# Low parts of the projection weights moved from GpSimd to VectorE, and the values' projection done in full fp32

**Trace summary.** How to read it: one execution, slowest core, us unless ns; L and a number is a source line. 1 busy time by engine, 2 the same in 40 slices (tenths; PEclk the granted TensorE clock), 3 DMA queues, 4 the chain that set the end, 5 groups by cost and what they waited for, 6 DMA issues and landing times.

```text
span 1423.5 us, 15745 instructions
## 1 busy us (share of the span) xinstructions
PE 1033.5 (73%) x6508; PEld 614.8 (43%) x6508; DVE 403.0 (28%) x587; ACT 277.0 (19%) x426; POOL 253.0 (18%) x105
## 2 busy tenths in 40 slices
PE   7789888888997867865865865685596586668553
PEld 6678877777785513411421431241142143124211
DVE  5565666566645202000300300200030030011006
ACT  4254554545533100000100100000010010000002
POOL 3555554554733120000000000000000000000002
PEclk8899998999998888978978988898897888879876
DMA  9453444524956799999999999999999999999992
GB/s 287 101 139 88 115 118 119 146 93 152 365 186 282 282 421 421 421 421 421 422 422 422 422 422 422 422 422 422 422 422 422 422 422 423 422 422 422 422 422 107
DMA packets 133875, 467.07 MB, mean 328 GB/s; under 512 B 5072, under 2 KB 72656, under 8 KB 84176
## 3 DMA queue, kind: packets, MB, share of 16 engines
q1 hardware_dynamic: 132976, 466.51, 83.4%
q10 hardware_dynamic: 864, 0.06, 0.0%
HBM read 464.45 MB, written 2.10 MB: 328 GB/s over the span
## 4 chain that ended last, share of the span: by engine, by line
DMA 48%; PE 34%; DVE 11%; issue 4%; SPq 2%; ACT 1%; DVEq 0%; ACTq 0%; POOL 0%
DMA attention<-in_w_exp_down 16%; DMA ring<-in_w_exp_down 14%; DMA ring<-in_w_exp_up 13%; PE bank L1328 6%; PE bank L1373 6%; DMA attention<-in_w_exp_gate 4%; PE bank L1313 3%; PE bank L1117 3%; DVE attention L842 3%; PE bank L1118 2%; PE bank L1119 2%; DVE small L801 2%; PE bank L1146 2%; PE bank L1148 2%; PE bank L1147 2%
## 5 line engine op out<-in xcount | busy, mean ns | idle before, releaser
L1328 PE MATMUL bank<-ring,ot_arena 128*32 128x512 f32 x1536 | 236.5, 772 | 148.7 <-DMA ring<-in_w_exp_up 120.4
L1373 PE MATMUL bank<-ring,xt_arena 128*32 128x512 f32 x768 | 130.8, 843 | 110.5 <-DMA ring<-in_w_exp_down 110.5
L1328 PEld LDWEIGHTS bank<-ring,ot_arena 128*32 128x32 f32 x1536 | 61.6, 137 | 313.9 <-issue 313.8
L486 POOL TENSOR_TENSOR ring_r<-ring,ring_r 128x2048 fp32r<-128x2048 f32 x36 | 166.6, 4641 | 69.3 <-ACT ring_r L552 69.3
L528 POOL TENSOR_TENSOR small<-small,cst 128x2 f32<-128x2 f32 x2 | 1.4, 714 | 924.6 <-DVE small L902 924.6
L1117 PE MATMUL bank<-hx_r,ring_r 128*128 128x256 f32 x512 | 152.8, 298 | 7.9 <-issue 7.9
L1118 PE MATMUL bank<-ln_gb_r,ring_r 128*128 128x256 f32 x512 | 148.9, 291 | 0.0
L1119 PE MATMUL bank<-hx_r,ring_r 128*128 128x256 f32 x512 | 148.4, 290 | 0.0
L1373 PEld LDWEIGHTS bank<-ring,xt_arena 128*32 128x32 f32 x768 | 36.2, 146 | 204.9 <-issue 204.9
L1313 PEld LDWEIGHTS bank<-ot_arena,hx 128*128 128x128 f32 x512 | 114.1, 311 | 19.6 <-issue 18.7
L1313 PE MATMUL bank<-ot_arena,hx 128*128 128x128 f32 x512 | 116.6, 386 | 2.7 <-DVE hx L330 2.7
(11 more groups left out here) (195 smaller groups left out, 1315.3 us busy)
## 6 DMA issues: line engine op xcount, KB each, us to landing
ring<-in_w_exp_up SPq DMA_DIRECT2D x62, 2048.0 KB, 29.3
ring<-in_w_exp_down SPq DMA_DIRECT2D x48, 2048.0 KB, 29.5
ring<-in_w_exp_gate SPq DMA_DIRECT2D x34, 2048.0 KB, 30.5
ring<-in_w_in SPq DMA_DIRECT2D x32, 1024.0 KB, 9.0
attention<-in_w_exp_gate SPq DMA_DIRECT2D x15, 2048.0 KB, 26.1
ln_gb<-in_w_exp_gate SPq DMA_DIRECT2D x15, 2048.0 KB, 21.7
ring<-in_w_out SPq DMA_DIRECT2D x16, 1024.0 KB, 5.1
ln_gb<-in_w_exp_down SPq DMA_DIRECT2D x8, 2048.0 KB, 30.9
```

Of the source, the lines that this page charges most:

```text
L486: pool.tensor_tensor(w_lo(4 * u + c), ring[:, 4 * u + c, :], w_hi(c), ALU.subtract).then_inc(lo_ready[c], 1)
L1328: last = mm(to, xg[:, k, cols], w[u // 2][:, u % 2, DE * kk:DE * kk + DE], start=(k == 0), stop=(k == KD - 1))
L1373: last = mm(to, hid_t[:, j, cols], w[u // 2][:, u % 2, 512 * c:512 * c + 512], start=(j == 0), stop=(j == FT - 1))
```

**Timings so far.**

- median of 3 runs: 1424.94 us (1424.17 to 1426.01)
- profiled execution, time and span: 1425.23 us, span 1423.5 us
- PE busy: 1033.5 us (73%)
- DVE busy: 403.0 us (28%)
- ACT busy: 277.0 us (19%)
- POOL busy: 253.0 us (18%), of which L486 (low parts) 36 of 4641 ns
- chain that ended last: DMA 48%, PE 34%, DVE 11%
- PE idle before L1117: 7.9 us in all

**Computes.**

```python
proj = jnp.einsum('bsd,dc->bsc', h, w_in[l])              # 2048 -> 3*1024 + 1024 + 2*128 columns
q_a, k_a, v_a, q_b, k_b, v_b = jnp.split(proj, IN_SPLITS, axis=-1)
o_a = stick_breaking_attention(q_a, k_a, v_a)             # 16 heads of 64
o_b = sliding_window_sink_attention(q_b, k_b, v_b, rel_bias, sinks)
mixed = jnp.concatenate([_rmsnorm(o_a, ...), _rmsnorm(o_b, ...)], axis=-1)
h = _layernorm(DEEPNORM_ALPHA * h + jnp.einsum('bsc,cd->bsd', mixed, w_out[l]), ...)
moe = hierarchical_moe(h, ...)                            # 32 experts, all their weights are read
h = _layernorm(DEEPNORM_ALPHA * h + moe, ...)
```

**Change tried.** GpSimd makes no low parts any more; VectorE makes all of them: in each pair those of chunks 0 and 1 after the softmax weights, that of chunk 2 after the exponents, and in the output projection all twelve later ones. Chunk 3 (v_a) of a pair is no longer split: TensorE multiplies it in full fp32 by the unrounded x, 16 matmuls where there were 48. ScalarE makes no high part of it either, and its high part of chunk 2 now stands ahead of the copy of the values.

```diff
@@ -269,7 +269,7 @@
         mix_mm, mix_a, mix_b, mix_stats = sem("mix_mm"), sem("mix_a"), sem("mix_b"), sem("mix_stats")
         ln_pow, parts_ready = sem("ln_pow"), sem("parts_ready")
         o_hi_ready, o_lo_ready = sem("o_hi_ready"), sem("o_lo_ready")
-        out_hi_ready, out_lo_pool, out_lo_dve = sem("out_hi_ready"), sem("out_lo_pool"), sem("out_lo_dve")
+        out_hi_ready, out_lo = sem("out_hi_ready"), sem("out_lo")
         ln_step, ln_stat, y_init = sem("ln_step"), sem("ln_stat"), sem("y_init")
 
         normed = [sem(f"normed{n}") for n in range(2)]
@@ -480,11 +480,6 @@
             for ahead in (sq_done, sq_b, sq_a):
                 pool.sem_inc(ahead, AHEAD)
 
-            def low_parts(n, u, c):
-
-                pool.wait_ge(hi_ready[c], n + 1)
-                pool.tensor_tensor(w_lo(4 * u + c), ring[:, 4 * u + c, :], w_hi(c), ALU.subtract).then_inc(lo_ready[c], 1)
-
             def square(s, which, raw_ready, done):
 
                 pool.wait_ge(raw_ready, s + 1 + AHEAD)
@@ -493,35 +488,12 @@
                 pool.wait_ge(done, s + 1 + AHEAD)
                 pool.tensor_tensor(sq_acc[:, which, :], sq_acc[:, which, :], squares[:, :], ALU.add).then_inc(sq_done, 1)
 
-            def pair(s, u, last):
-
-                low_parts(s + 1, 1 - u, 0)
-                low_parts(s + 1, 1 - u, 1)
+            with pool.Fori(0, PAIRS) as s:
                 square(s, 1, ob_raw, sq_b)
-                if last:
-                    square(s, 0, oa_raw, sq_a)
-                low_parts(s + 1, 1 - u, 2)
-                low_parts(s + 1, 1 - u, 3)
-                if not last:
-                    square(s, 0, oa_raw, sq_a)
-
-            for c in range(4):
-                low_parts(0, 0, c)
-            with pool.Fori(0, PAIRS // 2 - 1) as i:
-                for u in range(2):
-                    pair(2 * i + u, u, False)
-            for u in range(2):
-                pair(PAIRS - 2 + u, u, u == 1)
-
-            def out_low_parts(n):
-                pool.wait_ge(out_hi_ready, n - 3)
-                pool.tensor_tensor(w_lo(n % 8), ring[:, n % 8, :], w_hi(n), ALU.subtract).then_inc(out_lo_pool, 1)
-
+                square(s, 0, oa_raw, sq_a)
 
             pool.wait_ge(rms_step, 1)
             pool.tensor_tensor(rms, rms, cst[:, C_MH:C_MH + 4], ALU.pow).then_inc(rms_ready, 1)
-            for n in range(4, 16, 2):
-                out_low_parts(n)
 
             def ln_power(ln):
                 pool.wait_ge(ln_step, 3 * ln + 3)
@@ -577,7 +549,7 @@
                 act.wait_ge(chunk_in[4 * u + c], 8 * n + (16 - 8 * u))
                 copy(w_hi(c), ring[:, 4 * u + c, :]).then_inc(hi_ready[c], 1)
 
-            for c in range(4):
+            for c in range(3):
                 high_parts(0, 0, c)
 
             act.wait_ge(kb_mm, 1)
@@ -626,14 +598,14 @@
                 for e in range(2):
                     act.wait_ge(exp_abs, 2 * s + e + 1)
                     act.activation(zbuf[:, e, :], zbuf[:, e, :], ACT.Ln, bias=1.0).then_inc(log_ready, 1)
+                if not last:
+                    high_parts(s + 1, 1 - u, 2)
+                act.wait_ge(vt_mm, s + 1)
+                copy(vt_sb[:, :], bank[7][:, 0:T]).then_inc(vt_ready, 1)
                 if last:
                     act.wait_ge(ot_ready, 2 * (PAIRS - 1) + AHEAD)
                     for g in range(2):
                         o_high_parts(g)
-                else:
-                    high_parts(s + 1, 1 - u, 2)
-                act.wait_ge(vt_mm, s + 1)
-                copy(vt_sb[:, :], bank[7][:, 0:T]).then_inc(vt_ready, 1)
                 act.wait_ge(ob_mm, s + 1)
                 act.wait_ge(sq_b, s + AHEAD)
                 act.wait_ge(ot_ready, 2 * s + AHEAD)
@@ -646,7 +618,6 @@
                     act.wait_ge(expo_ready, 4 * s + 2 * e + 2)
                     act.activation(zbuf[:, e, :], zbuf[:, e, :], ACT.Exp).then_inc(a_ready, 1)
                 if not last:
-                    high_parts(s + 1, 1 - u, 3)
                     scale_qb(s + 1)
                 act.wait_ge(oa_mm, s + 1)
                 act.wait_ge(sq_a, s + AHEAD)
@@ -780,12 +751,20 @@
             for ahead in (expo_raw, ot_ready):
                 dve.sem_inc(ahead, AHEAD)
 
+            def low_parts(n, u, c):
+
+                dve.wait_ge(hi_ready[c], n + 1 if c < 3 else 1)
+                dve.tensor_tensor(w_lo(4 * u + c), ring[:, 4 * u + c, :], w_hi(c), ALU.subtract).then_inc(lo_ready[c], 1)
+
+            for c in range(3):
+                low_parts(0, 0, c)
+
             def o_low_parts(g):
                 dve.wait_ge(o_hi_ready, g + 1)
                 dve.tensor_tensor(o_lo[:, 2 * g:2 * g + 2, :], oT[:, 2 * g:2 * g + 2, :], o_hi[:, 2 * g:2 * g + 2, :],
                                   ALU.subtract).then_inc(o_lo_ready, 1)
 
-            def pair(s, last):
+            def pair(s, u, last):
                 for e in range(2):
                     dve.wait_ge(logits_mm, 2 * s + e + 1)
                     dve.tensor_tensor(logits_b[:, e, 0:P], bank[3 + e][:, 0:P],
@@ -810,6 +789,8 @@
                                       ALU.mult).then_inc(probs_ready, 1)
                     dve.tensor_scalar(probs_b[:, e, P + HD:ZW], probs_b[:, e, P + HD:ZW], sums[:, e, 1:2], None,
                                       ALU.mult).then_inc(probs_ready, 1)
+                low_parts(s + 1, 1 - u, 0)
+                low_parts(s + 1, 1 - u, 1)
                 for e in range(2):
                     sp_e = softp[:, ZW * e:ZW * e + ZW]
                     dve.wait_ge(log_ready, 2 * s + e + 1)
@@ -843,19 +824,26 @@
                                           ALU.min).then_inc(expo_ready, 1)
                 if last:
                     o_low_parts(2)
+                else:
+                    low_parts(s + 1, 1 - u, 2)
                 gain(0, oa_raw)
 
-            with dve.Fori(0, PAIRS - 1) as s:
-                pair(s, False)
-            pair(PAIRS - 1, True)
-
-
-            for g in range(3, 8):
+            with dve.Fori(0, PAIRS // 2 - 1) as i:
+                for u in range(2):
+                    pair(2 * i + u, u, False)
+            for u in range(2):
+                pair(PAIRS - 2 + u, u, u == 1)
+
+
+            o_low_parts(3)
+            low_parts(PAIRS, 0, 2)
+            for g in range(4, 8):
                 o_low_parts(g)
+            low_parts(PAIRS, 0, 3)
 
             def out_low_parts(n):
                 dve.wait_ge(out_hi_ready, n - 3)
-                dve.tensor_tensor(w_lo(n % 8), ring[:, n % 8, :], w_hi(n), ALU.subtract).then_inc(out_lo_dve, 1)
+                dve.tensor_tensor(w_lo(n % 8), ring[:, n % 8, :], w_hi(n), ALU.subtract).then_inc(out_lo, 1)
 
 
             dve.wait_ge(ss_mm, 1)
@@ -875,14 +863,12 @@
             dve.reduce_sum(part_g, w_r.rearrange("p k c -> p c k"), AX.X).then_inc(parts_ready, 1)
             dve.reduce_sum(part_b, w_r_b.rearrange("p k c -> p c k"), AX.X).then_inc(parts_ready, 1)
             dve.wait_ge(rms_ready, 1)
-            out_low_parts(5)
+            out_low_parts(4)
             for dc in range(4):
                 dve.wait_ge(x_scaled, dc + 1)
                 b0 = 4 * (1 - dc % 2)
                 for which, done in ((0, mix_a), (1, mix_b)):
                     dve.wait_ge(mix_mm, 4 * dc + 2 * which + 2)
-                    if 4 * dc + 2 * which + 7 < 16:
-                        out_low_parts(4 * dc + 2 * which + 7)
                     if which:
                         dve.wait_ge(mix_a, 2 * dc + 2)
                     for a in range(TA):
@@ -890,6 +876,10 @@
                         dve.scalar_tensor_tensor(part, bank[b0 + 2 * which + a][:, :],
                                                  rms[:, 2 * which + a:2 * which + a + 1], part,
                                                  ALU.mult, ALU.add).then_inc(done, 1)
+                    if dc < 3:
+                        for n in (5, 6) if which == 0 else (7, 8):
+                            if 4 * dc + n < 16:
+                                out_low_parts(4 * dc + n)
                 dve.wait_ge(mix_b, 2 * dc + 2)
                 for a in range(TA):
                     dve.bn_stats(stats[:, a, dc, :], hx[:, a, 512 * dc:512 * dc + 512]).then_inc(mix_stats, 1)
@@ -1119,6 +1109,14 @@
                     last = mm(to[:, 0:T], lo[:, k, :], x_hi[:, k, :], start=False, stop=(k == KD - 1))
                 last.then_inc(done, 1)
 
+            def project_values(s, u, to, done):
+
+                pe.wait_ge(chunk_in[4 * u + 3], 8 * s + (16 - 8 * u))
+                w = ring[:, 4 * u + 3, :].rearrange("p (k c) -> p k c", c=P)
+                for k in range(KD):
+                    last = mm(to[:, 0:T], w[:, k, :], xT[:, k, :], start=(k == 0), stop=(k == KD - 1))
+                last.then_inc(done, 1)
+
             def mix(n, c):
 
                 dc, g = divmod(n, 4)
@@ -1133,9 +1131,9 @@
                     if dc >= 2 and g == 0:
                         pe.wait_ge(mix_b, 2 * (dc - 1))
```

(6 more changed lines are left out.)

**After the run.** Change in run time: -4.8%.

The median after the change is 1355.8 us (1354.9 to 1357.08), against 1425.33 us of the kernel before in the same rounds: a ratio of 0.9517, 95% interval 0.9506 to 0.9528. That is 69.5 us less.

A forecast was written before the change was run, and what follows sets the result against it. TensorE was taken to set the attention pace, loads to bound the experts; 4.2 + 2.3 + 1.3 - 1.3 = 6.5 us a pair, 52 for eight, plus 3 at the start, give 55 us less: 1370 us, range 1358 to 1388.

The forecast's parts named there:

- GpSimd holds up VectorE's negated maximum: Attention pairs: VectorE's negated maximum of two columns takes 3.31 us because GpSimd's 4.52 us low part holds it up.
- TensorE's wait for the softmax weights: Attention pairs: with GpSimd out of the way, TensorE's 4.25 us wait goes, about 4.2 us a pair.
- Half clock behind that wait: Attention pairs, after the first gap: 5 us at half clock with 4.55 us of work; full clock saves 2.3 us.
- The second gap: Attention pairs, ahead of the stick-breaking output: TensorE idles 1.3 us, of the same kind as the first gap.
- Full fp32 costs 1.3 us a pair: Values' projection in each pair: 16 full fp32 matmuls take 7.1 us against 5.8 for 48, 1.3 us more.
- VectorE has room for three low parts of 2.3 us: Attention pairs: VectorE's three new low parts, 2.3 us each, fall where it waits for ScalarE or TensorE.
- Eight pairs, 52 us: Attention stage: a gain of 6.5 us a pair, 52 us for eight pairs.
- The start, 3 us: Kernel start, low parts of x beside GpSimd's work: another 3 us gained out of 7.9 us of idle time.
- The output projection stays: Output projection after the pairs: bound by TensorE, so its time does not change.
- The gain passes through the experts whole: Experts: bound by loads that start relative to the output projection's end, so the whole 55 us gain passes through.
- The rival: Attention pairs: TensorE waited for GpSimd's low parts themselves, and the change took away that dependence; no chance given.

**Why the prediction was right in its mechanism and wrong in its time.**

The main cause of the 69.5 us is that GpSimd makes no long subtractions any more. Two operands of 128x2048 took it 4.6 us, and while one ran, VectorE's instructions of some kinds stood still; TensorE waited for them, and then ran at half clock for a while. With needless subtractions of the same length and place given back to GpSimd, and all else of the change kept, the kernel took 1434.5 us instead of 1355.8: 78.7 us more, for results that nobody reads. With all low parts on VectorE, but the values still made of three products, it took 1346.5 us, 77.7 us less than the 1424.2 us of the kernel before in that comparison. So the move off GpSimd gains some 78 us, and the full fp32 projection, the other half of the change, gives back 9.3 of them. The new order of ScalarE's copies was kept in both kernels; what it does by itself was not measured.

Step by step, as the prediction had it:

- GpSimd holds up VectorE's negated maximum, 3.31 us for two columns: right. After the change it takes 0.23 us. Of the 16 in the kernel before 15 took 3.2 to 3.6 us, and each of them ended 0.02 to 0.03 us after one of GpSimd's subtractions; with the needless work they did so again. The Trainium skill, page "SBUF — State Buffer", section "Who interferes with whom", has VectorE's second port pair shared with GpSimd: a VectorE instruction in a two-port mode, or one with two inputs in SBUF against a GpSimd instruction that reads SBUF, needs it, whoever issues first has it for the whole instruction, and the other "fully blocks"; a reduce never contends. The trace agrees: GpSimd's subtraction started first, the 3.13 and 3.43 us end with it and not by their own size, while reduces at the same time took their normal 0.29 and 0.34 us. Which mode the negated maximum ran in, no run shows.
- TensorE's wait for the softmax weights, 4.2 us a pair, goes whole: right; the transposes after the change start with no wait. In the first pair it was only 1.1 us.
- Half clock behind that wait, 2.3 us a pair: right in kind, and too small. When VectorE alone was made to delay the softmax weights, with GpSimd idle, a wait of 2.62 us was followed by 5.9 us at a clock of 0.50, and a pair grew by 5.6 us on average. So a wait alone lowers the clock. The 2.3 us are those of one of the shortest pairs; over the six full periods it was 3.0 us on average (below).
- The second gap, 1.3 us ahead of the stick-breaking output, of the same kind: right; none is left in a pair after the change. TensorE waits there for ScalarE's exponentials, and these for VectorE. One minimum of two 128x128 operands in front of them took 4.29 us beside GpSimd's subtraction (two instructions of this kind lie in the 4.49 us of the row), and takes 0.29 after the change:

```profile
196.58 4.61 POOL L486 TENSOR_TENSOR ring_r<-ring,ring_r 128x2048 fp32r<-128x2048 f32 x1
197.05 4.49 DVE L842 TENSOR_TENSOR attention<-attention,cst 128x128 f32<-128x128 f32 x2
```

- Full fp32 costs 1.3 us a pair: right. The 16 matmuls take 7.10 us, and with the three products put back the kernel was 9.3 us faster, 1.2 us a pair.
- VectorE has room for three low parts of 2.3 us: right, and for a fourth as well. They fill time in which it waited for ScalarE and TensorE.
- Eight pairs, 52 us: they gave 55.0 (49.8 in seven periods, 5.2 in the last pair), and that the two are so near is partly luck. The 6.5 us a pair came from one pair of 38.1 us. In the kernel before the first period is 33.3 us and the next six are 38.0 to 39.4; after, all are 30.8. In the first pair only one negated maximum was held and the clock did not fall behind the short wait: it gave 2.5 us. The six others gave 7.9 us on average. TensorE was idle for 5.9 us in each, where the two gaps that the prediction counted make 5.5, and did 4.7 to 7.6 us of work at half clock, 6.0 on average, so 3.0 us were lost and not 2.3; less the 1.2 us of full fp32 that is 7.7. Windows of one of the longest of these periods, of one of 38.1 us, and of the half clock in the first of the two (busy us of TensorE, its weight loads, VectorE, ScalarE and GpSimd, then TensorE's clock, DMA share, GB/s):

```profile
94.50:133.90 39.40, 33.47 (x247) 30.76 (x246) 24.22 (x34) 19.25 (x33) 21.00 (x9) 0.87 0.42 107
172.50:210.60 38.10, 32.15 (x247) 29.48 (x246) 24.23 (x34) 19.25 (x33) 20.95 (x9) 0.91 0.43 110
105.50:113.50 8.00, 7.58 (x34) 6.46 (x35) 1.16 (x5) 5.64 (x14) 0.00 (x0) 0.50 1.17 287
```

- The start, 3 us: wrong, and this is the step that put the time outside the range; it was 9.7 us between the traces. The 3 us were not worked out from anything; with 9.7 in their place the prediction's sum gives 1363 us, inside its range. The trace before had eight low parts of x on VectorE that took 21.4 us, four of them 4.2 to 5.03 us each, for work of 0.68 us each: the same hold-up as in the pairs. TensorE's first projection waited 7.9 us for them, and then ran at a clock of 0.50 for its first 4.4 us: from its start to the first logits it took 13.6 us before and 11.6 after. With nothing but the first pair's low parts moved to VectorE the kernel took 1414.7 us, 9.5 less.
- The output projection stays: wrong by 3.4 us. TensorE was busy 7.97 of 11 us in one stretch of its first chunks before, and waited there twice, 3.0 us in all, for VectorE's low parts of the attention output. The trace before shows the same hold-up: two of them took 4.69 and 5.09 us beside two of GpSimd's subtractions, and the others 0.68:

```profile
356.75 9.61 POOL L486 TENSOR_TENSOR ring_r<-ring,ring_r 128x2048 fp32r<-128x2048 f32 x2 [0.38 <-ACT ring_r L552]
357.22 11.50 DVE L785 TENSOR_TENSOR ot_arena_r<-ot_arena,xt_arena_r 128x512 fp32r<-128x512 f32 x5 [1.51 <-ACT xt_arena_r L552]
```

  After the change 11.0 of 11 us are busy at the same place. The 3.0 us of waits stand in every kernel of this case in which GpSimd makes low parts there, and in none of the others, also not in the one with needless subtractions in the pairs. No run gave GpSimd needless work at this place alone.
- The gain passes through the experts whole: right. From the first gather to the end it is 954.1 us before and 954.0 after.

Start and output projection, 6.7 and 3.4 us too small, and the pairs, 3.0 too small, make 13.1 of the 14.2 us between 1370 and 1355.8. The mechanism was applied to the one place where it was first seen and not to every place in which VectorE's instructions ran beside GpSimd's.

The rival, that TensorE waited for GpSimd's low parts themselves, is refuted by the needless subtractions: they bring back 34.1 us of waits for the softmax weights (34.2 before) though nobody waits for them.

**What to carry to other kernels.**

When an instruction of VectorE takes many times what its size wants, look at what GpSimd was doing at its end. Here the held instructions ended 0.02 us (two columns) to 0.55 us (512 columns, 0.68 us of work) after GpSimd's. If they end so, then list every instruction of the same kind that runs beside GpSimd's, over the whole kernel, and price them all. Take the price of a pair from several pairs: here the periods of the kernel before were 38.0 to 39.4 us, and the first only 33.3. A change in what GpSimd does is worth what its timing hits: one subtraction less of four in each pair, with more work for TensorE, gave 27.8 us, and a somewhat shorter one in a slightly different place cost 32 us instead of 79. Where TensorE waits for some microseconds, add the half clock behind the wait: here 2.6 us of wait cost 5.6.

**What the runs showed of the hardware that was not expected.**

- GpSimd's 128x2048 subtraction took 4.6 us with two different operands and a rounded output, and 3.9 us in place with the same operand twice and no rounding (means of 34 each; 24 of the latter took 3.60).
- In the run with the shorter subtractions TensorE's clock stayed at 1.00 after one group of short waits and fell to 0.50 after the like one a pair later. In its windows the first line and the third have the waits (1.25 us busy of 3.0, 1.27 of 2.8), and the lines behind them 1.00 and 0.50:

```profile
166.00:169.00 3.00, 1.25 (x9) 0.81 (x9) 2.49 (x10) 1.88 (x7) 0.58 (x1) 1.00 0.36 106
169.00:200.00 31.00, 30.48 (x225) 27.63 (x223) 24.24 (x30) 15.84 (x26) 18.36 (x8) 1.00 0.49 126
200.00:202.80 2.80, 1.27 (x8) 0.87 (x10) 2.30 (x8) 1.98 (x8) 0.00 (x0) 0.97 0.54 160
202.80:206.00 3.20, 3.20 (x13) 2.46 (x13) 3.20 (x2) 2.10 (x5) 0.00 (x0) 0.50 1.19 301
```
